# A fused decoder layer on eight cores: where the heads' outputs are transposed, and the row length of the gates' operand

### What is the reference?

```python
    q = rotary(q.reshape(B, L, N_HEADS, DK), pos)
    k = rotary(k.reshape(B, L, N_HEADS, DK), pos) * (DK ** -0.5)
    v = v.reshape(B, L, N_HEADS, DV).astype(jnp.float32)
    o, R = retention(q, k, v, ret_state)        # 8 heads, DK 128, DV 256, chunks of 128 tokens
    mu = jnp.mean(o, axis=-1, keepdims=True)
    var = jnp.mean(jnp.square(o - mu), axis=-1, keepdims=True)
    o = ((o - mu) * lax.rsqrt(var + EPS)).reshape(B, L, D_V) * gn_gain.astype(jnp.float32)
    r = (jax.nn.silu(g_ret.astype(jnp.float32)) * o).astype(x.dtype)

    m = jax.nn.sigmoid(g_a) * a + jax.nn.sigmoid(g_r) * r
    x1 = x + rmsnorm(jnp.einsum('bld,de->ble', m, w_out), g_post_mix)
```

### Which lines change?

The nine tiles of 128 tokens of each pair of heads are no longer transposed by TensorE and copied by ScalarE. Right behind the normalising of a tile, ScalarE waits for its own two writes and starts a transposing transfer from `on` (or `onS`, the sample tile) straight into `mT`. The tile of the two context tokens (n = 1) keeps the old way. The normalising of tile n now waits for the transfer that read the same buffer, that of n - 2, and `m1` waits for the transfers. The rows of `mT` grow from 1154 to 1168 columns, with the 1154 used ones behind 14 unused. One semaphore is shared so that two new ones fit.

```diff
-            if n >= 2:
+            if n == 2:
                 steps.append(("ot", n - 1))
...
-    tail = {1: [("ot", 0), ("o", 9), ("z", (0, 2))], 2: [("sd", 9), ("nm", 9), ("ot", 8), ("z", (0, 3)), ("z", (0, 4))],
-            3: [("z", (1, 0))], 4: [("ot", 9), ("z", (1, 1))], 5: [("z", (1, 2))],
+    tail = {1: [("o", 9), ("z", (0, 2))], 2: [("sd", 9), ("nm", 9), ("z", (0, 3)), ("z", (0, 4))],
+            3: [("z", (1, 0))], 4: [("z", (1, 1))], 5: [("z", (1, 2))],
...
-        mT = V("mT", 36928, BF16, "p (k n) -> p k n", k=16)
+        mT = V("mT", 37376, BF16, "p (k n) -> p k n", k=16)[:, :, 14:1168]
...
             def normalise(hp, n, half):
...
+                if n >= 3:
+                    w.wait_ge(d_ot[n % 2], (hp, n - 2)) if n > 3 else w.wait_ge(p_att, ("ot", hp, 1))
...
                     elif step == "nm":
                         normalise(hp, n, 10 if n else 14)
+                        for i in (8, 0) if n == 8 else (n,) if n > 1 else ():
+                            c0, c1 = cols_of(LOOP[i])
+                            w.wait_own(a_gn)
+                            e.dma_start_transpose(out=mT[:, 4 * hp:4 * hp + 4, c0:c1], in_=onS if i == 0 else on[i % 2]
+                                                  ).then_inc(d_ot[i % 2].h, d_ot[i % 2].up((hp, i), 16))
...
                     elif step == "m1":
                         ch = 4 * hp + n
-                        w.wait_ge(a_T, ("ot", hp, 9))
+                        w.wait_ge(a_T, ("ot", hp, 1))
+                        w.wait_ge(d_ot[0], (hp, 0))
+                        w.wait_ge(d_ot[1], (hp, 9))
```

More of the change, by code:

```diff
@@ L279, in place @@
             return o
-        B_HT, B_MT, B_MISC, B_W, B_F, TOTAL = 0, 40960, 77888, 143936, 209472, 212832
+        B_HT, B_MT, B_MISC, B_W, B_F, TOTAL = 0, 40960, 78336, 143936, 209472, 212832
         place(B_HT, B_MT, ("hT", 40960))
-        place(B_MT, B_MISC, ("mT", 36928))
+        place(B_MT, B_MISC, ("mT", 37376))
         place(B_F, TOTAL, ("tab", 2368), ("identb", 256), ("stat", 480), ("gns", 256))
@@ L293, in build_program @@
               ("xa1", 4096))
-        place(A["htok"], B_W, ("tx", 1568), ("mask", 2048), ("zT", 4640), ("Rf", 2048), ("Rbf", 1024), ("qT", 4616),
+        place(A["htok"], B_W, ("tx", 1536), ("mask", 2048), ("zT", 4640), ("Rf", 2048), ("Rbf", 1024), ("qT", 4616),
               ("kT", 5120), ("v0", 1024), ("v1", 1024), ("vS", 1024), ("STm0", 512), ("STm1", 512), ("kS", 512),
@@ L338, in build_program @@
             "a_gl", "a_dn"))
-        d_gt, d_tab, d_ident, d_cs0, d_cs, d_hist, d_wpool, d_nr, d_np, d_sc0, d_sc, d_nc, d_misc, d_gb, d_yc = map(S, (
-            "d_gt", "d_tab", "d_ident", "d_cs0", "d_cs", "d_hist", "d_wpool", "d_nr", "d_np", "d_sc0", "d_sc", "d_nc", "d_misc",
+        d_gt, d_tab, d_ident, d_cs0, d_cs, d_hist, d_wpool, d_nr, d_np, d_sc0, d_sc, d_nc, d_gb, d_yc = map(S, (
+            "d_gt", "d_tab", "d_ident", "d_cs0", "d_cs", "d_hist", "d_wpool", "d_nr", "d_np", "d_sc0", "d_sc", "d_nc",
             "d_gb", "d_yc"))
@@ L349, in build_program @@
         d_mask = S("d_mask")
+        d_ot = [S("d_ot%d" % i) for i in range(2)]
         d_st = [S("d_st%d" % i) for i in range(5)]
@@ L366, in build_program @@
                   a_cast, a_sg, a_b, a_cv, a_gl, a_dn, d_gt, d_tab, d_ident, d_cs0, d_cs, d_hist, d_wpool, d_nr,
-                  d_np, d_sc0, d_sc, d_nc, d_misc, d_gb, d_yc] + d_x + d_ht + d_wk[0] + d_wk[1] + d_qk + d_u + d_v + d_g + [d_mask] + d_st + d_sto
+                  d_np, d_sc0, d_sc, d_nc, d_gb, d_yc] + d_x + d_ht + d_wk[0] + d_wk[1] + d_qk + d_u + d_v + d_g + [d_mask] + d_ot + d_st + d_sto
                  + d_wo + d_h2 + [d_gf] + d_bx + d_x1 + d_ut + d_up + d_dn + d_fg + d_fx + d_dx + d_y)
@@ L371, in build_program @@
         hT0 = V("hT0", 28672, BF16, "p (k n) -> p k n", k=16)
-        mT = V("mT", 36928, BF16, "p (k n) -> p k n", k=16)
-        Mw = [V("mT", 8192, BF16, "p (k n) -> p k n", boff=9232 * i, k=16) for i in range(4)]
-        Mall = V("mT", 36928, BF16, "p (q n) -> p q n", q=4)
+        mT = V("mT", 37376, BF16, "p (k n) -> p k n", k=16)[:, :, 14:1168]
+        Mw = [V("mT", 8192, BF16, "p (k n) -> p k n", boff=9344 * i, k=16) for i in range(4)]
+        Mall = V("mT", 37376, BF16, "p (q n) -> p q n", q=4)
         h2T = V("hT", 37376, BF16, "p (k n) -> p k n", k=16)[:, :, 14:1168]
@@ L1551, in sync_program @@
                 load_x(idx)
-            e.dma_start(out=np_h, in_=spraw[:, 8:15, :]).then_inc(d_misc.h, d_misc.up("all", 16))
+            e.dma_start(out=np_h, in_=spraw[:, 8:15, :]).then_inc(d_nc.h, d_nc.up("old", 16))
             w.wait_ge(p_M, (15, 1))
@@ L1657, in sync_program @@
                     load_fx(t + 3)
-            for sem in [d_misc, d_np, d_nr, d_nc] + d_sto + d_y:
+            for sem in [d_np, d_nr, d_nc] + d_sto + d_y:
                 w.wait_own(sem)
```

### Where does the old version spend its time?

How to read it: one execution, slowest core, us unless ns; L and a number is a source line. 1 busy time by engine, 2 the same in 40 slices (tenths; PEclk the granted TensorE clock), 3 DMA queues, 4 the chain that set the end, 5 groups by cost and what they waited for, 6 DMA issues and landing times.

```text
span 2131.5 us, 32860 instructions; the slowest of 8 cores (2124.2 to 2131.5 us)
## 1 busy us (share of the span) xinstructions
PE 2084.3 (98%) x12304; PEld 1160.6 (54%) x12304; DVE 988.8 (46%) x1777; ACT 784.4 (37%) x1603; POOL 104.6 (5%) x200
## 2 busy tenths in 40 slices
PE   5999999999999999999999999999999999999998
PEld 3455565556555655654456666666666665444443
DVE  3666634663566356634546555545555452000023
ACT  2753611451154125313345555555555552000010
POOL 1000000000000000100000000000000001001000
PEclk9999999999999999999999999999999999999999
DMA  9962673276338433947764433334343346927288
GB/s 158 220 166 81 146 128 70 85 151 103 65 115 150 79 75 110 167 79 185 208 173 86 79 60 69 70 62 78 60 71 69 62 77 132 166 58 138 62 257 274
DMA packets 99552, 247.42 MB, mean 116 GB/s; under 512 B 27306, under 2 KB 61610, under 8 KB 85810
## 3 DMA queue, kind: packets, MB, share of 16 engines
q0 software_dynamic: 28736, 133.18, 37.1%
q1 hardware_dynamic: 68068, 102.70, 15.5%
q10 hardware_dynamic: 2592, 9.44, 1.1%
HBM read 327.83 MB, written 46.35 MB: 176 GB/s over the span
## 4 chain that ended last, share of the span: by engine, by line
PE 94%; DMA 2%; DVE 2%; issue 1%; ACT 1%; DVEq 0%; POOL 0%; SPq 0%; ACTq 0%; POOLq 0%
PE ps L754 32%; PE ps L680 18%; PE ps L770 16%; PE ps L548 6%; PE ps L560 6%; PE ps L733 5%; PE ps L574 2%; PE ps L527 2%; PE ps L502 2%; DMA arena<-wk 1%; DMA arena<-arena 1%; PE ps L694 1%; PE ps L585 1%; PE ps L665 1%; PE ps L490 1%
## 5 line engine op out<-in xcount | busy, mean ns | idle before, releaser
L754 PE MATMUL ps<-arena 128*128 128x384 bf16 (+1 forms) x4224 | 687.9, 326 | 1.3 <-DMA arena<-arena 1.3
L754 PEld LDWEIGHTS ps<-arena 128*128 128x128 bf16 x4224 | 413.2, 98 | 275.9 <-issue 1.7
L680 PE MATMUL ps<-arena 128*128 128x384 bf16 (+1 forms) x2304 | 379.6, 326 | 0.0
L770 PE MATMUL ps<-arena 128*128 128x512 bf16 x1584 | 342.2, 379 | 0.4 <-DVE arena L1382 0.4
L680 PEld LDWEIGHTS ps<-arena 128*128 128x128 bf16 x2304 | 224.8, 98 | 147.7
L770 PEld LDWEIGHTS ps<-arena 128*128 128x128 bf16 x1584 | 154.9, 98 | 187.4 <-issue 0.8
L1337 DVE SCALAR_TENSOR_TENSOR arena<-arena 128x1184 f32<-128x1184 f32 x88 | 127.7, 1451 | 267.1 <-ACT arena L1005 257.8
L932 ACT ACTIVATE arena<-ps 128x386 f32<-128x386 f32 x144 | 70.5, 492 | 281.6 <-PE ps L680 243.1
L560 PE MATMUL ps<-arena 128*128 128x512 bf16 x640 | 150.4, 379 | 0.0
L548 PE MATMUL ps<-arena 128*128 128x384 bf16 (+2 forms) x768 | 140.8, 335 | 1.2 <-DVE arena L1200 0.9
L1340 DVE SCALAR_TENSOR_TENSOR arena<-arena 128x1184 f32<-128x1184 f32 x88 | 127.7, 1451 | 9.5 <-DVE arena L1337 0.5
(11 more groups left out here) (147 smaller groups left out, 1915.7 us busy)
## 6 DMA issues: line engine op xcount, KB each, us to landing
arena<-wup POOLq DMA_DIRECT2D x44, 1024.0 KB, 7.8
arena<-wg POOLq DMA_DIRECT2D x48, 512.0 KB, 10.5
arena<-wdn POOLq DMA_DIRECT2D x44, 512.0 KB, 8.5
arena<-xall SPq DMA_DIRECT2D x17, 1024.0 KB, 6.9
arena<-sr SPq DMA_DIRECT2D x64, 256.0 KB, 3.8
nr_s<-arena SPq DMA_DIRECT2D x64, 256.0 KB, 2.3
x1d<-arena SPq DMA_DIRECT2D x9, 1024.0 KB, 4.4
arena<-x1d SPq DMA_DIRECT2D x9, 1024.0 KB, 10.8
```

The costliest lines, as they stand in the source:

```text
L680: ins = e.matmul(ps[:, bank * 512:bank * 512 + c1 - c0], lhsT=gate_slot(hp, i)[:, kc, :], rhs=hT[:, kc, 126 + c0:126 + c1], start=(kc == 0 ...
L754: ins = e.matmul(ps[:, bank * 512:bank * 512 + c1 - c0], lhsT=wb[:, kc, hf * 128:(hf + 1) * 128], rhs=h2T[:, kc, c0:c1], start=(kc == 0), ...
L770: ins = e.matmul(PSf(bank), lhsT=actT[:, kc, 128 * t:128 * t + 128], rhs=DS[down_slot(pc)][:, kc % 4, :], start=(kc == 0), stop=(kc == NJ ...
```

### How fast was the old version?

| | |
|---|---|
| median of 3 runs | 2134.68 us (2133.16 to 2456.38) |
| the profiled execution's own time | 2133.4 us |
| its span, slowest core | 2131.5 us (cores 2124.2 to 2131.5) |
| TensorE matmuls busy | 2084.3 us, 98% of the span |
| VectorE busy | 988.8 us, 46% |
| ScalarE busy | 784.4 us, 37% |
| TensorE in the chain that ended last | 94% |
| TensorE busy between 190 and 900 us | 703.14 of 710 us |
| ScalarE busy between 190 and 900 us | 253.21 of 710 us |
| DMA engines' mean share between 190 and 900 us | 0.53 |
| granted TensorE clock, all cores | 0.995 to 0.998 |

### What happened to the run time?

The edit cost 3.9% of the run time.

| | before | after |
|---|---|---|
| median | 2134.43 us (4 runs) | 2220.58 us (4 runs) |
| the profiled execution's own time | 2133.4 us | 2207.98 us |
| its span, slowest core | 2131.5 us (core 3) | 2206.4 us (core 7) |
| TensorE busy | 2084.3 us | 2091.6 us |
| TensorE not busy (span less busy) | 47.2 us | 114.8 us |

The kernel became slower: the ratio is 1.0386, 95% interval 1.035 to 1.0423. Two executions, one on each side of the comparison, ran with one die at a lower clock and are left out of it.

What follows compares the result with a forecast made beforehand. The prediction took TensorE to bound the kernel: 12 us of transposes and 5.6 us of waits saved, about 17 us, less 2 us for ScalarE's lateness, gave 2119 us from 2134.43 us, between 2111 and 2138 us.

Steps and rivals of the forecast that it cites:

- the 2% bound: whole kernel: chance 0.02 for faster by over 2%, 0.94 for within 2%, 0.04 for slower.
- TensorE is the bound: mixing stage: TensorE is busy 703 of 710 us, so work leaving its queue comes off the end.
- Taking off 144 transposes saves 12 us: TensorE's queue, mixing stage: 36 sets of four full-size transposes go, 8 to 14 us, taken as 12.
- the two bounds that were named: TensorE time per set of four transposes: 0.23 us at the least, 0.39 us by the busy time.
- The transposes' waits of 5.6 us: TensorE's waits for ScalarE's normalising, four places, one in each pair of heads: 5.6 us go too.
- ScalarE is late by the issues: ScalarE, 1.5 us late a tile if issues take 2.1 us; reaches TensorE from the fifth tile, 2 us off the gain.
- the 2.1 us that were assumed: issue time on ScalarE, taken from SyncE's transfers of four times the data, which held its queue 2.1 us.
- The last transfers meet the weight loads: end of each pair of heads: about four gate groups of 2.6 us and four PSUM banks cover the landing.
- The strongest way to the other side: issues over 2 us delay 20 tiles by 1 us, late landings cost 5 us a pair: 40 lost against 17 won.
- The longer rows of `mT`: the operand's rows in `mT`: their greater length costs nothing that a row of the profile shows.

### Why was the prediction wrong?

The prediction was 2119 us, within 2111 to 2138, at no change by the 2% bound; measured were 2220.58 us, 3.86% slower. The main cause of the loss is that the transfers issued at the end of each pair of heads landed only 20 to 46 us after their issue (eleven of twelve): each is 544 small packets, and on the DMA engines these take turns, one for one, with the 0.35 to 0.8 us packets of the weight loads for the next pair. VectorE's multiplication waits for them (48.1 us), their issue holds ScalarE for up to 12 us, and behind both the gate matmuls of TensorE wait (67.9 us). With those loads issued later the same kernel took 2141.3 us; with the same move the kernel before the change stayed at 2134.5 us.

- *TensorE is the bound, so what leaves its queue comes off the end unless something makes it wait.* Right as a rule, and the exception became the result. TensorE's idle time rose from 47.2 to 114.8 us, of which 67.9 us are waits of the gate matmuls.
- *Taking off 144 transposes saves 12 us.* Too large. The busy time of their line was 14.9 us and became 1.0 us, but TensorE's total went down by 7.3 us only, if one leaves out what the gate matmuls gained (379.6 to 394.2 us while the total rose by 7.3). With the loads moved it was 6.0 us. The lower of the two bounds that were named, 8 us from start to start of the next group, was the better one: a group's own busy time overlaps its neighbours'.
- *The transposes' waits of 5.6 us for the normalising disappear.* Right.
- *ScalarE is late by the issues, which costs 2 us in all.* Too small, though an issue was shorter than the 2.1 us that were assumed: 1.24 us in the median. With the weight loads issued later, waits of TensorE of 12.4 us for ScalarE's evictions and casts and of 6.8 us for VectorE stood where 6.2 us had stood: 13 us more, of which no run says how much each issue costs. So even undisturbed transfers cost a little more than they saved, and the measured ratio is 1.0021.
- *The last transfers meet the weight loads, but four groups of 2.6 us and four PSUM banks of slack cover it.* This is the step that failed. The slack was counted, but the landing beside the loads was not: the only landing in the working, 4.5 us for transfers of four times the data, is from a stretch (1000 to 1110 us) in which no weight load ran. Beside weight loads they took 20 to 46 us. The kernel before had a hint of it in its own transfers at the end of a pair of heads: a 256 KB store of the state (`nr_p`) was out for 18.7 us and a mask for 13.8 us, against 2.3 us for the 256 KB stores elsewhere (`nr_s`). Its issues between 190 and 900 us (number, KB each, median us to landing):

```profile
nr_s<-arena SPq DMA_DIRECT2D x61, 256.0 KB, 2.3
...
nr_p<-arena SPq DMA_DIRECT2D x4, 256.0 KB, 18.7
arena<-masks SPq DMA_DIRECT2D x3, 256.0 KB, 13.8
```

- *The strongest way to the other side: 2158 us.* Late landings behind the weight loads were the right mechanism, with 5 us in each pair; issues of over 2 us at every tile did not come (1.24 us in the median). It was 62 us short, as the gate matmuls waited 8.2, 11.1, 33.8 and 14.7 us in the four pairs.

Two things that came with it are not needed for the loss. The issues themselves held ScalarE for up to 12 us; with the last three transfers of each pair as plain copies in as many pieces no issue of these took over 0.9 us, and the kernel still took 2217.5 us. The transposing is not it either, by the same run. The number of packets is: as plain copies of the same bytes in a third of the pieces, with the weight loads where they were, the kernel took 2168.2 us. The longer rows of `mT` were never run alone; they are in the run with the loads moved, which came within 0.21% of the kernel before, so they are not the loss, but what they cost by themselves is not shown.

One part stays open. On the profiled core half of the gate matmuls' wait, 33.8 of 67.9 us, is in the third pair of heads, and there the packets of the transfers were for a time slow in themselves, which the turns do not explain. It does not carry the result: the other seven cores waited 9.1 to 19.5 us in that pair, and 42.8 to 64.2 us in all.

The sum: of the 74.9 us between the two profiled spans, 67.6 us are idle time of TensorE, and 14.6 us are gate matmuls that ran slower behind the waits, less the 7.3 us saved. Behind such a wait the granted clock is low (stretch, length, busy time of TensorE, its weight loads, VectorE, ScalarE and GpSimd, then the clock, the DMA engines' share and GB/s):

```profile
950.00:960.00 10.00, 0.11 (x1) 0.00 (x0) 2.04 (x2) 0.00 (x0) 0.00 (x0) 0.75 0.66 124
960.00:970.00 10.00, 8.58 (x42) 4.71 (x43) 5.37 (x9) 1.48 (x3) 0.74 (x2) 0.74 0.01 2
970.00:980.00 10.00, 10.00 (x63) 6.01 (x62) 2.77 (x2) 1.97 (x4) 1.38 (x3) 1.00 0.96 162
```

TensorE idled from 950 to 960 us, and the granted clock was 0.74 in the ten microseconds in which it resumed and 1.00 in the next ten. In stretches of 2 us it is 0.50 from 956 to 964 us, which is 1.2 GHz, 0.70 in the next 2 us, and 1.00, 2.4 GHz, from 966 us on. The Trainium skill, "TensorE: Matmul & The Clock Gate", section "Part 1: The HAM clock gate", says that the engine is at 1.2 GHz when idle and at 2.4 GHz when busy; the trace agrees.

### What carries over to other kernels?

A transfer's landing must be read from a stretch with the traffic that it will meet, and here its number of packets mattered, not its bytes: as an estimate, multiply the packets per DMA engine by the packet time of the other queue (34 by 0.35 us is 12 us for a transfer of 128 KB in the last pair of heads, 34 by 0.81 us is 27 us in the first), and let it end where the other queue pauses. A transfer that many small pieces make up and that an in-order queue waits for should not be started next to a bulk load that could as well go later. Taking 0.2 us of work off the bounding engine did not pay here even without the contention (ratio 1.0021), as it put 1.2 us of issue, in place of a copy of 0.6 us, on the engine that frees its PSUM banks.

### What did the runs show of the hardware?

- While weight loads ran, the DMA engines alternated between the queues packet by packet, whatever the size: 1577 packets with 0.38 MB beside 1579 with 5.75 MB in the fourth pair of heads, 229 with 0.06 MB beside 229 with 1.74 MB in the first, and 680 beside 680 with plain copies in a third of the pieces. When the loads paused, 1504 ran beside 72 in 4 us. The Trainium skill, "DMA: Bandwidth & Descriptors", section "Queues, rings and completion order", says that each engine round-robins between the queue rows that have work, "at *packet* granularity"; the trace agrees.
- The issue of a transposing transfer can hold its engine: 1.2 us in the median, and 8.9 to 10.7 us for three that were issued beside weight loads while two earlier ones of their queue were out. Two others in that position took 2.1 and 3.4 us, and plain copies in as many pieces never over 0.9 us.
- Beside weight loads, transposing packets were at times much slower in themselves. In the third pair of heads of the changed kernel, 689 to 712 us, 546 packets took 77.1% of the engines' time, 0.52 us each (0.771 by 16 by 23 us, by 546), against 0.03 us from 919 to 955 us (8.4% of 36 us by 16, by 1577), and the 108 weight packets 2.2 us each; here the turns were not one for one. The plain copies in as many pieces showed no such stretch (queue 10 took 2.7% of the engines in the whole span, against 3.9%). What causes it stays open; it isn't needed for a loss of this size, since the plain copies lost as much.

```profile
q10 hardware_dynamic: 546, 0.13, 77.1%
q0 software_dynamic: 108, 0.52, 65.5%
```
